# Expert matrices 10 to 41 of each layer: one 2 MB load with 16 KB rows in place of two 1 MB halves with 8 KB rows

### What does this kernel compute?

```python
def _moe(x, router_w, router_b, w_gate, w_up, w_down):
    ...
    gates = jnp.einsum('nk,nke->ne', wts, jax.nn.one_hot(eidx, N_EXPERTS, dtype=f32)).astype(x.dtype)
    y = jnp.zeros_like(xt)
    for e in range(N_EXPERTS):
        h = jax.nn.silu(xt @ w_gate[e]) * (xt @ w_up[e])
        y = y + gates[:, e:e + 1] * (h @ w_down[e])
    return y.reshape(B, T, D)
```

### What was edited?

`whole(n)` picks matrices 10 to 41 of each layer. Such a matrix is loaded by one DMA of 2 MB, with 16 KB in a row per partition, after both waits of `free`; it counts on `w_full` alone, and TensorE waits for the whole matrix before its first half. Matrices 0 to 9 and 42 to 47 keep their halves.

```diff
+        def whole(n):
+
+            return any(first + 10 <= n < first + 6 * (PAIRS - 1) for first in (L_MOE0, L_MOE1))
+
         def landed(n, half=0):
 
             loads = [m for m in range(n + 1) if slot_no(m) == slot_no(n)]
             if half:
-                loads = [m for m in loads if L_MOE0 <= m < L_KV or m >= L_MOE1]
+                loads = [m for m in loads if (L_MOE0 <= m < L_KV or m >= L_MOE1) and not whole(m)]
             return after(f"w_{('full', 'rest')[half]}{slot_no(n)}", 16 * len(loads))
...
                             free(i, half)
+                            if whole(n0 + i):
+                                if half:
+                                    fetch(n0 + i, 2 * j + e, k, S(f"w_full{slot_no(n0 + i)}"))
+                                continue
                             fetch(n0 + i, 2 * j + e, k, S(f"w_{('full', 'rest')[half]}{slot_no(n0 + i)}"),
                                   slice(half * (SLOT // 2), (half + 1) * (SLOT // 2)))
...
                             if c % 4 == 0:
-                                pe.wait_ge(S(f"w_{('full', 'rest')[c // 4]}{slot_no(n0 + 6 * j + 2 * k + e)}"),
-                                           landed(n0 + 6 * j + 2 * k + e, c // 4))
+                                half = 0 if whole(n0 + 6 * j + 2 * k + e) else c // 4
+                                pe.wait_ge(S(f"w_{('full', 'rest')[half]}{slot_no(n0 + 6 * j + 2 * k + e)}"),
+                                           landed(n0 + 6 * j + 2 * k + e, half))
...
                 def weights(half):
                     for e in range(2):
+                        half = 0 if whole(n0 + 6 * j + 4 + e) else half
                         pe.wait_ge(S(f"w_{('full', 'rest')[half]}{slot_no(n0 + 6 * j + 4 + e)}"), landed(n0 + 6 * j + 4 + e, half))
```

### What does the profiler show before the change?

One profiled execution on the slowest core, in us unless ns is written; L12 is line 12 of the kernel. 1 busy time (PEld: TensorE's weight loads), 2 busy tenths in 40 slices (PEclk: granted clock), 3 DMA queues, 4 the chain that ended last, 5 costly groups with the idle time before them and its releaser, 6 DMA issues.

```text
span 1091.0 us, 23650 instructions
## 1 busy us (share of the span) xinstructions
PE 1021.8 (94%) x10201; PEld 687.9 (63%) x10202; DVE 543.3 (50%) x1084; ACT 367.1 (34%) x744; POOL 66.4 (6%) x101
## 2 busy tenths in 40 slices
PE   5999978899999999999998999989889999999997
PEld 4988977888857544444443899977557544444443
DVE  6866657666676921313124845765546722121225
ACT  3345645443342611111112534654325311101113
POOL 3002000011010000000000112022000000000000
PEclk9999999999999999999999899999879999999998
DMA  9713000022373999999999705259756499999993
GB/s 315 255 53 78 2 4 3 4 62 43 118 262 143 395 359 424 423 423 421 423 423 389 281 2 180 103 217 324 262 190 261 176 375 422 423 424 422 422 412 105
DMA packets 58252, 273.28 MB, mean 250 GB/s; under 512 B 5201, under 2 KB 7770, under 8 KB 34082
## 3 DMA queue, kind: packets, MB, share of 16 engines
q1 hardware_dynamic: 48256, 237.45, 54.6%
q0 software_dynamic: 9264, 33.97, 9.6%
q10 hardware_dynamic: 626, 0.32, 0.1%
HBM read 265.29 MB, written 6.46 MB: 249 GB/s over the span
## 4 chain that ended last, share of the span: by engine, by line
PE 82%; DVE 10%; ACT 3%; issue 2%; DVEq 1%; ACTq 1%; DMA 1%
PE ps L858 77%; PE ps L1599 1%; PE ps L1002 1%; ACT arena L1746 1%; ACT arena L1743 1%; DVE arena L2255 1%; DVE xtm_lo L2703 1%; DVE arena L2563 1%; PE ps L1425 1%; DMA arena<-in_const 1%; PE ps L1281 1%; DVE arena L2393 0%; DVE arena L2363 0%; DVE pwr_lo L2261 0%; DVE arena L2394 0%
## 5 line engine op out<-in xcount | busy, mean ns | idle before, releaser
L858 PE MATMUL ps<-arena 64*64 64x64 f32 (+12 forms) x7464 | 592.0, 320 | 26.1 <-ACT arena L1746 7.5
L858 PEld LDWEIGHTS ps<-arena 64*64 64x64 f32 (+5 forms) x7464 | 304.4, 137 | 285.3 <-issue 226.2
L1746 ACT COPY arena<-ps 128x512 f32<-128x512 f32 (+6 forms) x290 | 122.5, 445 | 276.8 <-PE ps L858 142.3
L2665 DVE TENSOR_TENSOR arena<-arena,ps 128x512 f32<-128x512 f32 x16 | 17.3, 1081 | 153.7 <-PE ps L858 153.7
L1743 ACT ACTIVATE arena<-ps,arena 128x256 f32<-128x256 f32 (+4 forms) x98 | 46.0, 505 | 111.1 <-PE ps L858 80.6
L2686 DVE SCALAR_TENSOR_TENSOR yy_lo<-ps,arena,yy_hi 128x512 fp32r<-128x512 f32 x32 | 22.7, 746 | 111.5 <-ACT yy_hi L1743 111.5
L1743 ACT ACTIVATE pw_hi<-arena 128x1024 fp32r<-128x1024 f32 x40 | 42.3, 1058 | 86.1 <-PE ps L858 84.7
L858 PE MATMUL ps<-px_hi,pw_hi 128*128 128x336 f32 x192 | 63.6, 331 | 1.6 <-DVE pw_lo L2470 1.0
L858 PE MATMUL ps<-px_lo,pw_hi 128*128 128x336 f32 x192 | 61.4, 320 | 0.0
L858 PE MATMUL ps<-px_hi,pw_lo 128*128 128x336 f32 x192 | 61.3, 320 | 0.0
L1743 ACT ACTIVATE yy_hi<-ps,arena 128x512 fp32r<-128x512 f32 x32 | 20.5, 685 | 107.1 <-PE ps L858 107.1
(11 more groups left out here) (248 smaller groups left out, 1357.8 us busy)
## 6 DMA issues: line engine op xcount, KB each, us to landing
arena<-in_moe_w_gate SPq DMA_DIRECT2D x64, 1024.0 KB, 14.6
arena<-in_moe_w_up SPq DMA_DIRECT2D x64, 1024.0 KB, 17.3
arena<-in_moe_w_down SPq DMA_DIRECT2D x64, 1024.0 KB, 15.5
arena<-in_rwkv_w_rkv SPq DMA_DIRECT2D x5, 2048.0 KB, 20.8
arena<-in_w_kv_shared SPq DMA_DIRECT2D x4, 2048.0 KB, 18.6
arena<-in_cache_k POOLq DMA_DIRECT2D x16, 512.0 KB, 5.3
arena<-in_cache_v POOLq DMA_DIRECT2D x16, 512.0 KB, 5.4
arena<-in_rwkv_w_out SPq DMA_DIRECT2D x2, 2048.0 KB, 11.8
```

The lines of the kernel that those rows point to most:

```text
L858: return pe.matmul(out, lhsT, rhs, start=start, stop=stop)
L1746: return act.copy(out, in_)
L2665: tt(HH.rearrange("p (k q) -> p q k", k=NF), HS.rearrange("p (q k) -> p q k", k=NF), bank(3).rearrange("p (q k) -> p q k", k=NF), ALU.mult ...
```

### What were the times without the change?

| what | us |
| --- | --- |
| median of three runs | 1093.58 |
| lowest, highest | 1089.52, 1093.69 |
| the profiled execution's own time | 1092.65 |
| its span in the profile | 1091.0 |
| TensorE matmul (PE) busy | 1021.8 (94%) |
| VectorE (DVE) busy | 543.3 (50%) |
| ScalarE (ACT) busy | 367.1 (34%) |
| share of the span on the last chain: PE | 82% |

### What was predicted before the run?

It took PE and the DMA engines as nearly equal limits. Rate and late start cancel, the coarser wait costs 0 to 1.4 us a layer: about 1 us more, so 1094 us, range 1090 to 1098.

### Did it help?

| | before | after |
| --- | --- | --- |
| median of seven runs, us | 1093.58 | 1097.20 |
| lowest, highest, us | 1089.52, 1095.18 | 1095.61, 1100.68 |
| span of the profiled execution, us | 1091.0 | 1095.5 |
| share of PE, of DMA on the last chain | 82%, 1% | 78%, 4% |
| DMA packets of the span | 58252 | 49036 |

The account below looks back on a forecast made before the run.

Parts of the forecast that it names:

- Two limits lie almost on each other: From 404 to 540 us: PE busy 134.84 of 136 us while the DMA engines are full at 423 GB/s.
- faster loads can save about 1.4 us in the first layer and 1 us in the second: Weight waits on the last pair's up and gate, at a layer's end: faster loads save some 2.5 us in all.
- Rows of 16 KB raise the rate by about 1.5%: Loads of 32 matrices: half the packets give back some 2.4 us of 159 us at 423 GB/s.
- the 3% that would have ended all waits: Strongest opposing case: rate up 3%, loads run ahead, all waits end, 1091 us; no chance of its own given.
- The queue stands idle up to 2.5 us longer where the ring first drains: At 396 to 400 us: matrix 11's early half comes 3.5 us later, idling the queue for up to 1 MB's time.
- A late issue further on costs nothing, the queue being full: After the first drain: the queue is full, so issuing a load late costs nothing.
- Rate and late start cancel: Over a layer: the gain of some 2.4 us offsets the up to 2.5 us of longer idle queue.
- The coarser wait shows at pair 6's up and in place of pair 7's wait: Pair 6's up may wait 2 to 3 us, replacing pair 7's 1.4 us; costs 0 to 1.4 us a layer.
- TensorE's clock after the wait: TensorE behind the coarser wait: the prediction has no term for its clock.

### Why was the prediction wrong by 3 us?

The main cause: with 2 MB loads the first half of matrix 11 is issued 3.5 us later, at the one place of a layer where the DMA queue has run empty. Issuing that single 1 MB transfer late, with all else as before, made a layer 2.6 us longer and the kernel 0.55% slower (interval 0.37 to 0.73%). Keeping early halves for matrices 10 to 13 and changing the rest took the whole loss away (0.9990 of the time before, 0.9974 to 1.0006). The prediction named this cost and gave its size rightly; it then set it off against a gain that is smaller.

The forecast was 1094 us, with a sum of about 1 us more. The median, 1097.20 us, lies in the range given, 1090 to 1098 us, thanks to its width alone; the sum does not hold, as the traces show 4.9 us more. Step by step:

- **Two limits lie almost on each other, and faster loads can save about 1.4 us in the first layer and 1 us in the second: right.** In the first layer PE was busy for 134.84 of 136 us beside full DMA engines. With the higher rate kept and both costs avoided (16 KB rows for matrices 14 to 37 only) the stages became 1.5 and 1.4 us shorter, the waits at their ends went, and the kernel took 1090.83 us against 1093.33 (0.9983 of the time before, 0.9966 to 0.9999).
- **Rows of 16 KB raise the rate by about 1.5%: right.** The full queue moved 429 GB/s in place of 423, 1.4%; the 3% that would have ended all waits did not come. The Trainium skill, "Perfetto Trace Analysis", section "DMA Optimizations", says that larger DMAs use the bandwidth better, and that splitting a DMA into smaller ones may let some start sooner where the engines are mostly idle. The runs agree with both: 1.4% where the queue is full, and 1.1 MB less in 28 us with the one half of matrix 11 issued late where it is empty.
- **The queue stands idle up to 2.5 us longer where the ring first drains: right.** From 16 to 44 us behind the stage's first gate matmul the engines moved 341 GB/s in place of 376. That is 1.0 MB, 2.3 us at 423 GB/s. With matrices 10 to 41 issued late and nothing else changed it was 1.1 MB, and a layer took 2.6 us more.
- **A late issue further on costs nothing, the queue being full: right.** Matrix 11 alone issued late costs as much as 32 late ones.
- **"Rate and late start cancel": the step that failed first.** It set a gain of 2.4 us a layer against a loss of 2.5 us. What counts is when matrix 39, the last of pair 6's up, has landed, since with the change TensorE wants all of it at 168.0 us behind the stage's first gate matmul, and waits for it. In the first layer it landed at 170.3 us before, at 172.9 us with the late issue alone and at 171.1 us with the change. So the late start cost 2.6 us there, the rate gave back 1.8 us, and 0.8 us was left; the second layer's landings, 170.2, 172.8 and 171.0 us, say the same, which makes 1.6 us for both. Part of the shortfall is that two of the 32 matrices come behind that wait. With the coarse wait taken out at pair 6 (matrices 10 to 37 only) a layer was still 1.0 to 1.1 us longer.
- **The coarser wait shows at pair 6's up and in place of pair 7's wait: right in kind and place, small in size.** By the prediction's own terms, 2 to 3 us in place of 1.4 us, it costs 0.6 to 1.6 us a layer; the sum put it at 0 to 1.4 us and took about 1 us for both layers. With only TensorE's waits changed, and the loads as before, it made a wait of 2.3 us and cost 0.8 us a layer, 1.6 us for both. With the 0.8 us of lost lead the wait came to 3.1 us, and the first layer, in which pair 7 lost 1.6 us less than before, grew by 1.6 us.
- **TensorE's clock after the wait: put at nothing.** In the second layer the granted clock fell to 0.50, 1.2 of 2.4 GHz, for about 3 us behind the wait, and 30 matmuls took 8.78 us where they took 7.08 us in the first layer: 1.7 us. The first layer's equal wait left the clock at 1.00. By the Trainium skill, "TensorE: Matmul & The Clock Gate", section "HAM oscillation — how this bites in real kernels", a wait for loads can put the engine back on its slow clock, 1.2 of 2.4 GHz. The second layer agrees with it, and the first does not show it. How often it comes in timed runs is open: there is one profile of the change.

The pieces add up: in the first layer 0.8 us (late start less rate) and 0.8 us (coarse wait) make the 1.6 us measured, and in the second layer the clock's 1.7 us on top make the 3.3 us. Forecast was about 1 us for both layers; the traces show 4.9 us and the timed runs 3.1 to 6.5 us. Once the rate is set off, the late start thus weighs no more than the coarse wait; it is called the main cause because it is the largest single cost and because its removal alone took the whole loss away, which removing the coarse wait did not.

### What carries over to other kernels?

In this ring of buffers a coarser load, issued later, cost nothing while the queue was full and the time of the whole delayed transfer where the queue was empty; waiting for the larger piece cost more than 0.2 us only where TensorE had no lead left. So look for the drained stretch (here some eight microseconds, 20 to 28 us behind the first gate matmul) and keep the fine grain there and at the end, where the lead is gone, and the coarse one between: of the kernels tried here that one was the fastest, 1090.83 us against 1093.33. A lead lost early isn't won back when both sides run at full speed: matrix 11 came 2.5 us late and so did matrix 39, some 140 us later, where it showed as a wait far from its cause. When a gain and a cost are set against each other, compare them at the wait that ends last, by the time at which the load lands there.

### What did the runs show of the hardware?

A packet of 16 KB in place of two of 8 KB, with half as many DMAs, is worth 1.4% on a full queue (429 against 423 GB/s), though 8 KB rows look large already; no run separates the longer rows from the fewer DMAs. Two waits of the same length, 3.1 us, in two layers of one execution left the granted clock at 1.00 once and dropped it to 0.50 for about 3 us once.
